# Macaron trunk on eight cores: two passes of three token tiles become five tiles in two sets, with a spilled residual and split weight rings

### What does this kernel compute?

```python
def swiglu(h, w_gate, w_up, w_down):
    a = jnp.einsum('bsd,df->bsf', h, w_gate)
    b = jnp.einsum('bsd,df->bsf', h, w_up)
    return jnp.einsum('bsf,fd->bsd', jax.nn.silu(a) * b, w_down)
...
        x = x + 0.5 * rmsnorm(swiglu(h, ffn_w_gate[i, 0], ffn_w_up[i, 0], ffn_w_down[i, 0]), g[1])
        h = rmsnorm(x, g[2])
...
        x = x + rmsnorm(m, g[3])
        h = rmsnorm(x, g[4])
        x = x + 0.5 * rmsnorm(swiglu(h, ffn_w_gate[i, 1], ffn_w_up[i, 1], ffn_w_down[i, 1]), g[5])
```

### What does the change do?

All 2112 tokens go through a sublayer before the next begins, in five tiles of 424 columns (the last has 416), in a set of three and a set of two; each set streams the sublayer's weights again. The residual lies in DRAM (xd) and is loaded and stored once for each tile and sublayer; input and output are laid out by channel on the host, so that nothing is transposed. Seven buffers of a tile serve as FFN sums, residual and mixer scratch. Gate/up and down weights have rings of eight slots each. Norm chains are placed among the matmuls by a list scheduler that keeps estimated times when it builds the program. VectorE adds squares pairwise, so that two matmuls sum them where there were eight. FFN groups have 6, 5, 6, 5 chunks.

```diff
-TS = 352
-NTILE = 3
-NPASS = 2
...
-RING = 10
...
+TS = 424
+NT = 5
...
+NGU = 8
+NDN = 8
...
+GMAX = 6
+NBIG = 7
...
+            if not forced:
+                eng, fn, reads, writes, kw = what[0]
+                now = self.now()
+                if P.ready(reads, writes) > now + self.AHEAD[eng]:
+                    return False
+                if eng != "pe" and P.free[eng] > now + self.SLACK[eng]:
+                    return False
...
+    xd = nc.dram_tensor("xd", [NT, 128, TW], F32, kind="Internal").ap()
...
-    xT = nc.alloc_sbuf_tensor("xT", [128, NCH, NTOK], F32)
...
-    acc = nc.alloc_sbuf_tensor("acc", [128, NCH, NTOK], F32)
-    b2 = nc.alloc_sbuf_tensor("b2", [128, NCH, NTOK], BF16)
-    ring = nc.alloc_sbuf_tensor("ring", [128, RING, SLOTW], BF16)
...
+    hT = nc.alloc_sbuf_tensor("hT", [128, NT, NCH, TS], BF16)
+    acc = nc.alloc_sbuf_tensor("acc", [128, NBIG, TW], F32)
...
+    ringg = nc.alloc_sbuf_tensor("ringg", [128, NGU, GUW], BF16)
+    ringd = nc.alloc_sbuf_tensor("ringd", [128, NDN, DNW], BF16)
+    gt = nc.alloc_sbuf_tensor("gt", [128, 2, GMAX, TS], BF16)
...
+    HALVES = [tuple(range((NT + 1) // 2)), tuple(range((NT + 1) // 2, NT))]
+    LATE = [tuple(range(NT // 2)), tuple(range(NT // 2, NT))]
+    sets_of = [LATE if l % 2 and s_ else HALVES for kind, l, s_ in SUBS]
...
+    GU = Ring("gu", ringg, NGU, 0, GUW, gu_sem, 3600.0)
+    DN = Ring("dn", ringd, NDN, GUW, SLOTW, dn_sem, 1800.0)
...
+    def ch_square(ch, src_fn, skeys_fn, t, fine=False):
...
+        for half in range(2):
+            cs = range(half * 4, half * 4 + 4)
+            ch.op("act", lambda a, half=half: a.activation(out=hT[:, t, half * 4:half * 4 + 4, 0:w], in_=src_fn(half), func=AF.Square),
+                  reads=skeys_fn(cs), writes=hkeys(t, cs), cost=act_ns(4 * w))
...
+        kw = dict(cost=dve_ns(2 * w))
+        ch.group([
+            ("dve", lambda v: v.tensor_tensor(out=sv, in0=hv[0], in1=hv[1], op=ALU.add), hkeys(t), [("ssum",)], kw),
+            ("dve", lambda v: v.tensor_tensor(out=sv, in0=sv, in1=hv[2], op=ALU.add), hkeys(t, (4, 5)) + [("ssum",)], [("ssum",)], kw),
+            ("dve", lambda v: v.tensor_tensor(out=hv[0], in0=sv, in1=hv[3], op=ALU.add), hkeys(t, (6, 7)) + [("ssum",)], hkeys(t, (0, 1)), kw),
+        ])
...
-            for c in range(NCH):
-                mm = pe.matmul(pss[:, 0:TS], lhsT=ones_bf[:], rhs=b2[:, c, cols], start=(c == 0), stop=(c == NCH - 1))
+            for c in range(2):
+                mm = pe.matmul(pss[:, 0:w], lhsT=ones_bf[:], rhs=hT[:, t, c, 0:w], start=(c == 0), stop=(c == 1))
...
+    def ch_post(ch, l, n, t, s, A, X, half, keep=False):
...
+            cs = range(hf * 4, hf * 4 + 4)
+            eng = "dve"
+            ch.op(eng, lambda g_, hf=hf: g_.tensor_tensor(
+                out=acc4[:, X["a"], hf * 4:hf * 4 + 4, 0:w], in0=acc4[:, X["a"], hf * 4:hf * 4 + 4, 0:w],
+                in1=acc4[:, A["a"], hf * 4:hf * 4 + 4, 0:w], op=ALU.add),
+                reads=okeys(X, cs) + okeys(A, cs), writes=okeys(X, cs), cost=dve_ns(4 * w) if eng == "dve" else pool_ns(4 * w))
...
+    def make_chain(si, t):
...
+            ch.need(("fin", si, t))
+            ch.call(lambda: A.update(a=amap.pop(t)))
+            if k >= 2:
+                ch.need(("x", k - 2))
+            X = ch_load(ch, t, xd if si else x_in, {})
...
+                ch_post(ch, l, n, t, s, A, X, kind == "ffn")
+            if nxt is not None or t < LAST:
+                ch_store(ch, t, X, xd if nxt is not None else y_o)
...
+            ch_pre(ch, nl, 2 if nk == "conv" else (0 if ns == 0 else 4), t, s, X)
+            ch.mark(("h", si + 1, t))
...
+        for k, ts in enumerate(sets_of[si]):
+            groups = [6, 5, 6, 5]
...
+            seq = [(gi, t) for gi in range(ng) for t in ts]
...
+                    P.op("pe", fo, reads=[("g", u, jj) for jj in range(G)] + [DN.key(s) for s in slots], writes=[("pso", io)], cost=G * mm_ns(w))
+                    if opens:
+                        P.op("act", lambda e: e.activation(out=acc4[:, a, c, 0:w], in_=pso[io][:, 0:w], func=AF.Copy),
+                             reads=[("pso", io)], writes=[("acc", a, c)], cost=act_ns(w))
+                    else:
+                        P.op("dve", lambda v: v.tensor_tensor(out=acc4[:, a, c, 0:w], in0=pso[io][:, 0:w], in1=acc4[:, a, c, 0:w], op=ALU.add),
+                             reads=[("pso", io), ("acc", a, c)], writes=[("acc", a, c)], cost=dve_ns(w))
...
+                        if closes:
+                            DN.release(slots)
...
```

More of the change, by code:

```diff
@@ L15, with mm_ns, dve_ns, act_ns @@
 NFC = 22
[L16 to L19, removed]
-TS = 352
-NTILE = 3
-NPASS = 2
-GROUPS = [5, 5, 4, 4, 4]
-GMAX = 5
-RING = 10
-SLOTW = 3072
+SEQ = 2048
+NSQ = 16
+NSM = NSQ * 4
+NTOK = SEQ + NSM
+TS = 424
+NT = 5
+LAST = NT - 1
+NPL = SEQ - LAST * TS
+HIST = 15
+SW = NSQ * 19
+NGU = 8
+NDN = 8
+GUW = 2048
+DNW = 1024
+SLOTW = GUW + DNW
+GMAX = 6
+NBIG = 7
+NRS = 3
 EPS = 1e-6
 N_CORES = 8
[L29 to L34, removed]
+N_LAYERS = 4
+N_SLOTS = 4 * 44 + 2 * 11 + 2 * 1
+TW = NCH * TS
+TABLE_NS = 1283.0
+LOAD_NS = 11000.0
+def mm_ns(w):
+    return 2.4 + w / 2.4
+def dve_ns(n):
+    return 160.0 + n / 0.96
+def act_ns(n):
+    return 172.0 + n / 1.2
+def pool_ns(n):
+    return 154.0 + 2.27 * n
 class Prog:
@@ L45, in __init__ @@
         self.final_tokens = {}
[L46 to L103, removed]
+        self.free = {n: 0.0 for n in self.eng}
+        self.est_w = collections.defaultdict(float)
+        self.est_r = collections.defaultdict(float)
+        self.est_q = collections.defaultdict(float)
+        self.table = "silu"
     def dma_sem(self, name):
@@ L108, in dma_sem, with ready, op @@
         return s
-    def _op(self, eng, fn, reads=(), writes=(), dma_sem=None, final=False):
+    def ready(self, reads, writes):
+        t = 0.0
+        for r in reads:
+            t = max(t, self.est_w[r])
+        for w in writes:
+            t = max(t, self.est_w[w], self.est_r[w])
+        return t
+    def op(self, eng, fn, reads=(), writes=(), cost=500.0, dma_sem=None, final=False, table=None, queue=None):
         e = self.eng[eng]
@@ L147, in _op @@
         e["ops"].append((waits, fn, inc))
+        start = max(self.free[eng], self.ready(reads, writes))
+        if table is not None and table != self.table:
+            self.table = table
+            start = max(self.free[eng] + TABLE_NS, start)
+        if dma_sem is not None:
+            self.free[eng] = start + 60.0
+        else:
+            self.free[eng] = start + cost
+        if eng == "pool" and dma_sem is None and cost > 600.0:
+            self.free["dve"] = max(self.free["dve"], start) + 0.55 * cost
+        end = start + cost + 60.0
+        if queue is not None:
+            begin = max(start, self.est_q[queue])
+            self.est_q[queue] = begin + cost
+            end = begin + cost + 2500.0
         for r in reads:
             self.readers.setdefault(r, {})[tok[0].num] = tok
+            self.est_r[r] = max(self.est_r[r], end)
         for w in writes:
@@ L152, in _op @@
             self.readers[w] = {}
+            self.est_w[w] = end
+            self.est_r[w] = 0.0
         if final:
@@ L211, in _, with __init__, op, group @@
                     h.wait_ge(s, v)
[L213 to L221, removed]
+class Chain:
+    def __init__(self):
+        self.items = collections.deque()
+    def op(self, eng, fn, reads=(), writes=(), **kw):
+        self.items.append(("ops", [(eng, fn, list(reads), list(writes), kw)]))
+    def group(self, ops):
+        self.items.append(("ops", ops))
+    def mark(self, m):
+        self.items.append(("mark", m))
+    def need(self, m):
+        self.items.append(("need", m))
+    def call(self, fn):
+        self.items.append(("call", fn))
+    def take(self, box):
+        self.items.append(("take", box))
@@ new lines, with __init__, now, step @@
+class Sched:
+    SLACK = {"pe": 0.0, "act": 1200.0, "dve": 3000.0, "pool": 3000.0, "sp": 4000.0}
+    AHEAD = {"pe": -300.0, "act": 1500.0, "dve": 1500.0, "pool": 1500.0, "sp": 6000.0}
+    def __init__(self, P):
+        self.P = P
+        self.chains = []
+        self.done = set()
+        self.floor = 0.0
+        self.free_slots = None
+    def now(self):
+        return max(self.P.free["pe"], self.floor)
+    def step(self, ch, forced):
+        P = self.P
+        kind, what = ch.items[0]
+        if kind == "mark":
+            self.done.add(what)
+        elif kind == "need":
+            if what not in self.done:
+                return False
+        elif kind == "call":
+            what()
+        else:
+            if not forced:
[4 more added lines that the diff above has]
+                if eng != "pe" and P.free[eng] > now + self.SLACK[eng]:
+                    return False
+            for eng, fn, reads, writes, kw in what:
+                P.op(eng, fn, reads, writes, **kw)
+        ch.items.popleft()
+        return True
```

(359 more changed lines are left out.)

909 lines of the change are left out of this document (334 added, 575 removed).

### What did one profiled run look like?

How to read it: one execution, slowest core, us unless ns; L and a number is a source line. 1 busy time by engine, 2 the same in 40 slices (tenths; PEclk the granted TensorE clock), 3 DMA queues, 4 the chain that set the end, 5 groups by cost and what they waited for, 6 DMA issues and landing times.

```text
span 5887.5 us, 76218 instructions; the slowest of 8 cores (5696.2 to 5887.5 us)
## 1 busy us (share of the span) xinstructions
PE 4964.6 (84%) x30208; PEld 3064.3 (52%) x30208; DVE 2439.9 (41%) x4900; ACT 1937.9 (33%) x3961; POOL 722.5 (12%) x1188
## 2 busy tenths in 40 slices
PE   6989999939988989975979789996698978989398
PEld 4545555615655556542646455553365644656155
DVE  1244333363434534355332543435434363343634
ACT  2133323134232433324141343423514135151342
POOL 0011001030101101013010110102201011010401
PEclk7777787858999999987989899997799989999599
DMA  4333222311333314230332332332032431414121
GB/s 85 70 55 60 38 54 45 74 34 30 68 70 70 66 38 81 49 70 17 70 97 49 70 66 40 79 60 60 8 74 45 92 65 29 90 29 92 34 49 47
DMA packets 64230, 341.58 MB, mean 58 GB/s; under 512 B 7390, under 2 KB 7646, under 8 KB 63840
## 3 DMA queue, kind: packets, MB, share of 16 engines
q0 software_dynamic: 57600, 314.60, 28.3%
q1 hardware_dynamic: 6272, 22.10, 1.1%
HBM read 641.66 MB, written 11.02 MB: 111 GB/s over the span
## 4 chain that ended last, share of the span: by engine, by line
PE 70%; DVE 10%; ACT 8%; DMA 5%; issue 4%; POOL 3%; ACTq 0%; POOLq 0%; SPq 0%; DVEq 0%
PE psa L172 44%; PE pso L172 23%; DVE acc L172 5%; PE pss L172 4%; DMA ring<-wstream 4%; ACT L172 3%; DVE hreg L172 2%; ACT b L172 2%; POOL xT L172 2%; DVE mt L172 1%; ACT pss L172 1%; POOL mt L172 1%; DVE b L172 1%; POOL ring L172 1%; ACT sa L172 1%
## 5 line engine op out<-in xcount | busy, mean ns | idle before, releaser
L172 PE MATMUL psa<-hreg,ring 128*128 128x352 bf16 x18432 | 2991.1, 325 | 168.8 <-DMA ring<-wstream 94.5
L172 PEld LDWEIGHTS psa<-hreg,ring 128*128 128x128 bf16 x18432 | 1860.5, 101 | 1244.7 <-DMA ring<-wstream 72.5
L172 DVE TENSOR_TENSOR gt<-psa,sa 128x352 bf16<-128x352 f32 x1056 | 553.7, 524 | 2452.2 <-PE psa L172 2059.2
L172 PE MATMUL pso<-gt,ring 128*128 128x352 bf16 x8448 | 1424.8, 327 | 147.0 <-DVE acc L172 140.2
L172 ACT ACTIVATE sa<-psa 128x352 f32<-128x352 f32 x1056 | 488.1, 464 | 2573.3 <-PE psa L172 2546.1
L172 PEld LDWEIGHTS pso<-gt,ring 128*128 128x128 bf16 x8448 | 842.1, 101 | 684.5 <-DVE acc L172 208.7
L172 DVE TENSOR_TENSOR acc<-pso,acc 128x352 f32<-128x352 f32 x1536 | 791.7, 523 | 224.2 <-PE pso L172 179.2
L172 POOL DMA_DIRECT2D ring<-wstream x400 | 214.0, 554 | 2881.6 <-PE pso L172 2834.0
L172 POOL TENSOR_TENSOR xT<-xT,acc 128x352 f32<-128x352 f32 x360 | 333.4, 953 | 1616.0 <-DVE acc L172 1505.4
L172 PE MATMUL pss<-b,ones_bf 128*128 128x352 bf16 x1152 | 273.1, 397 | 211.2 <-ACT b L172 81.5
L172 PE MATMUL pso<-b,ring 128*128 128x352 bf16 x960 | 186.9, 356 | 311.4 <-DVE b L172 307.0
(11 more groups left out here) (56 smaller groups left out, 1369.1 us busy)
## 6 DMA issues: line engine op xcount, KB each, us to landing
ring<-wstream POOLq DMA_DIRECT2D x400, 768.0 KB, 12.6
mt<-x_in SPq DMA_DIRECT2D x16, 512.0 KB, 7.7
y_o<-mt SPq DMA_DIRECT2D x16, 512.0 KB, 3.2
stg<-spool SPq DMA_DIRECT2D x4, 480.0 KB
ps_s<-spool SPq DMA_DIRECT2D x4, 352.0 KB
ps_s<-stg SPq DMA_DIRECT2D x32, 16.0 KB
mt<-x_in SPq DMA_DIRECT2D x2, 128.0 KB, 3.1
stg<-sconv SPq DMA_DIRECT2D x4, 64.0 KB
```

What stands on the lines that cost most here:

```text
L172: ins = attr(*a, **k)
```

### How fast was the old version?

| what | value |
|---|---|
| time, median of 3 runs | 5866.64 us (5746.62 to 6058.61) |
| span of the profiled execution | 5887.5 us, slowest of 8 cores (5696.2 to 5887.5) |
| TensorE, matmul busy | 4964.6 us, 84% |
| VectorE, ScalarE, GpSimd busy | 41%, 33%, 12% |
| granted clock, median of cores 0 to 3 and 4 to 7 | 0.883 and 0.912 |
| chain that ended last | PE 70%, DVE 10%, ACT 8%, DMA 5% |

### What was predicted before the run?

TensorE was taken to bound the kernel: 4285 us of matmuls, 350 us of idle time (start and end, weights, chains and their low clock) and 250 us for a low clock sum to 4885 us, range 4680 to 5230.

### What happened to the run time?

Change in run time: -21.5%.

| | before | after |
|---|---|---|
| median of all runs, us | 5806.63 | 4730.88 |
| runs compared, us | 5746.51, 5746.62 | 4512.78, 4516.63 |
| ratio, 95% interval | | 0.7853 (0.7835 to 0.7872) |
| span of the profiled execution, us | 5887.5 (cores 5696.2 to 5887.5) | 4511.2 (cores 4497.3 to 4511.2) |

A forecast was written before the change was run, and what follows sets the result against it.

The forecast's parts named there:

- idle time as the larger part of the gain: TensorE's 923 us idle: one set's norms and pooling now run beside the other set's FFN, about 190 us for two tiles.
- The floor: All matmuls on TensorE at 0.42 ns per column, the rate where nothing holds it: from about 4410 to 4285 us.
- the clock term: TensorE's busy stretches at clock 0.81, as in one window before, on 1200 us of work: about 250 us.
- The waits: TensorE's idle time: 100 us at start and end, 100 on weights, 150 on chains and their low clock; 350 us.
- The first 100 and the last 110 us: Start and end of the kernel: 100 us of TensorE idle time expected there.
- weights between them: TensorE's short waits at group changes, as six down slots come free only when the last tile's group closes: 100 us.
- chains and the low clock: TensorE's waits for chains, and the low clock that comes with them: 150 us.
- The way to the other side: Fixed program order with wrong estimates: 120 norms wait 10 us each in TensorE's queue, giving back 1200 us, or 6000; slower 0.05.
- Fewer norm matmuls: Norm sums on TensorE: 1152 matmuls become 240 of 424 columns, from 171 us to 43 us.

### Why the prediction missed its range though its direction held

**The main cause.** The kernel went from 5746.5 to 4512.8 us because one set's norm and mixer chains now run beside the other set's matmuls: TensorE's idle time fell from 908 us (core 4 of the kernel before) to 176 us. With the two sets run one after the other and all else kept, idle time was 999 us and the kernel took 5463.3 us. So 950 of the 1234 us hang on the turns, given the order of the queues; the other parts of the change (wider tiles, no transposes, fewer norm matmuls, split rings) share the remaining 283 us. The prediction had named this mechanism, idle time as the larger part of the gain.

**The floor held.** The prediction put all matmuls at 4285 us, at the rate of an undisturbed window of before. After, 560 matmuls of 424 columns take 100 us at clock 1.00, 178.6 ns each; 24,080 of them, the last tile's a little narrower, make 4284 us. The Trainium skill's page "TensorE: Matmul & The Clock Gate", section "Wait — 56ns, not 53.3ns?", gives a start-to-start time of N columns at 2.4 GHz and about 2.5 ns more. That makes an estimate of 179.2 ns for 424 columns by its figures; the trace agrees within 0.6 ns.

**The step that failed is the clock term, 250 us for stretches at 0.81.** It makes 250 of the 372 us between the 4885 us predicted and the 4513 us measured. It was read from one window of the slowest core and charged to 1200 us of the new kernel's work. The same window of the same execution on another core shows that the matmul stream alone did not bring this clock (240 to 300 us of the kernel before, counted from each core's first instruction; core 1, then core 4):

```profile
240.00:300.00 60.00, 60.00 (x335) 36.15 (x333) 23.02 (x45) 6.04 (x13) 2.12 (x4) 0.81 0.28 53
```
```profile
240.00:300.00 60.00, 60.00 (x404) 39.34 (x402) 23.56 (x46) 12.45 (x27) 2.12 (x4) 1.00 0.37 69
```

Both cores are full of matmuls, and one has 335 at 0.81, the other 404 at 1.00. Core 0 was at 0.81, too, and the other six at 1.00, two of core 1's own die among them; and core 1 itself ran 405 at 1.00 from 1800 to 1860 us. What brought the 0.81 then is open. After, in the profiled execution, the eight cores have a mean clock of 0.984 to 0.986, and nothing of the term was spent. The Trainium skill's page "TensorE: Matmul & The Clock Gate", section "Seeing it yourself", tells of a peak-current limiter at 13/16 of the clock (0.8125) and advises to budget 1.95 GHz for dense matmuls on all cores. Core 1's 0.81 agrees with that level. The profiled execution of the changed kernel disagrees with the budget: all eight cores were within 0.6 us of fully busy from 2100 to 2600 us, at 1.00. At that budget 4284 us of matmuls would be 5270 us, an estimate by the page's figure; 4335.6 us were measured.

**The waits were put too high by some 120 us.** The prediction gave 350 us to waits and the low clock behind them. Measured were 176 us idle and about 52 us of low clock (4335.6 - 4284), 228 us. The first 100 and the last 110 us had some 65 us of idle time where 100 were given, weights between them made 41 us where 100 were given, and chains and the low clock the remaining 122 us where 150 were given. With the gate/up slots held back as in a joined ring, waits on weights were some 165 us; their early release had not been priced. With both terms as measured the sum is the span again: 4284 + 176 + 52 = 4512 us.

**The way to the other side was real; its price per norm was right, its total in part luck.** The prediction named a wrong fixed order, with norm matmuls waiting in TensorE's queue: 120 norms at 10 us, 1200 us on top of 4885, which it put at 6000 us. With the scheduler's estimates ignored, 118 of the 120 norm sums did wait, 1199.8 us in all, and the kernel took 6051.7 us. But that is 1539 us above 4512.8: matmuls took 144 us more at a mean clock of 0.868, and TensorE waited 313 us at pooling products as well. That the sum had started too high made up for it. The estimates are good enough: in the changed kernel these waits are 69.7 us.

**Fewer norm matmuls, 128 us by the prediction.** With eight matmuls instead of two, matmul time grew by 129.5 us, but the kernel only by some 77 us. The adds on VectorE cost the difference: TensorE's waits for their result, at the few places where nothing else was ready, were 69.7 us, and with eight matmuls 14.7 us were left of such waits.

### What carries over to other kernels?

In this kernel a norm chain cost TensorE next to nothing where another set of tiles had a whole sublayer of matmuls to run meanwhile and the chain's own few matmuls were queued when their input was ready; one without the other gave 5463 or 6052 us instead of 4513. More tiles in flight do not replace that: one set of five took 5078 us. Before a low clock in a window is charged to a new kernel, look at the same window on the other cores.

### What did the hardware show beyond this?

All eight cores ran matmuls with at most 0.6 us of idle time at the full 2.4 GHz (granted clock 1.00) for 500 us: 2797 to 2802 matmuls on each. The weight loads held the DMA engines longer, which cost the kernel little: 312.5 MB in 114,336 packets held the engines for 41.9% of 4511.2 us, 1890 us, where 314.6 MB in 57,600 packets had taken 28.3% of 5887.5 us, 1666 us; whether the split or the residual's traffic beside it lengthened them was not separated. The residual's loads, 15.4 us to landing, hid well: VectorE's residual adds waited 1.3 us for them in all.
